# Reordering the last down products, the norm sums and the table turns between two layers of a hybrid backbone

## What was changed

In pass 1 the three pieces of product 2 are made together, then the three of product 4. The sums of the new h of set 1 go behind the second block row of product 4. The used-counts of the down weights follow: each block of pass 1 is free once product 4 has used it. In layer 1 the down sum for set 0 goes behind step 3 of quarter 0, the eight sums of the new h of set 0 go one behind each step of quarter 1, the second table's turns go ahead of quarter 3, and the turns of U stand together. On ScalarE the copy of quarter 0 goes ahead of the squares of set 0, and the copies and the spreading of the second table go ahead of the copy of quarter 3.

```diff
             if n in (2, 4):
-                return 14 * FU + 12 * NG + (2 if n == 2 else 4)
+                return 14 * FU + 12 * NG + (1 if n == 2 else 1 + len(ROWS))
...
-                        used.append(("ffn_p", 14 * FU + 12 * NG + (1, 3, 4)[s] if p else 14 * FU + 14 * s + 14))
+                        used.append(("ffn_p", down_made(1, 2) + s + 1 if p else 14 * FU + 14 * s + 14))
...
                 down_root(0, 0)
+                early_tokens()
                 next_squares(0)
-                early_tokens()
                 down_root(0, 1)
...
                     copy_t1(2)
+                    spread_in(l, 0, 1, range(4, 8))
                     copy_t1(3)
-                    copy_w(l, 0, 1, range(4, 8))
                     for i in range(8):
                         copy_u(l, i)
                     copy_r(0, 0, range(4, 8))
                     copy_x(0)
-                    spread_b(l, 0, 1)
...
-                def second(s, between=lambda k: None):
+                bank_free(1, 2)
+                for s, (r0, n) in enumerate(ROWS):
+                    a12 = blocks(1, s)[1]
                     for k in range(r0, r0 + n):
                         for m in range(2):
                             last = part(2, k, m, a12[:, k - r0, P * m:P * m + P], by_half(hid[:, FU + k, :])[:, 0])
                         if k == FU - 1:
                             last.then_inc(sem("ffn_p"), 1)
-                        between(k)
-                def fourth(s):
+                        if k == 2:
+                            down_sum(1)
+                bank_free(1, 4)
+                pe.wait_ge(sem("ffn_s"), down_summed(1, NG - 1, 8))
+                for s, (r0, n) in enumerate(ROWS):
+                    a22 = blocks(1, s)[3]
                     for k in range(r0, r0 + n):
                         for m in range(2):
                             last = part(4, k, m, a22[:, k - r0, P * m:P * m + P], by_half(hid[:, k, :])[:, 1])
-                    last.then_inc(sem("ffn_p"), 1)
-                def late_mean(k):
-                    if k == 2:
-                        down_sum(1)
-                bank_free(1, 2)
-                second(0, late_mean)
-                bank_free(1, 4)
-                pe.wait_ge(sem("ffn_s"), down_summed(1, NG - 1, 8))
-                fourth(0)
-                second(1)
-                second(2)
-                for i in range(KC):
-                    next_sum(1, i)
-                fourth(1)
-                fourth(2)
+                        if k == r0 + n - 1:
+                            last.then_inc(sem("ffn_p"), 1)
+                        if k == 1:
+                            for i in range(KC):
+                                next_sum(1, i)
...
                     def first_mean(k):
-                        if k == 1:
+                        if k == 3:
                             down_sum(0)
-                    def first_sum(k):
-                        for i in range(KC) if k == 5 else ():
-                            next_sum(0, i)
                     project_half(0, first_mean)
-                    project_half(1, first_sum)
+                    project_half(1, lambda k: next_sum(0, k))
                     turn_in(l, 0, 0, range(4, 8))
                     project_half(2)
+                    turn_in(l, 0, 1, range(4, 8))
                     project_half(3)
-                    turn_in(l, 0, 1, range(4, 8))
                     for i in range(4):
+                        turn_u(i)
+                    for i in range(4, 8):
                         turn_u(i)
                     pe.wait_ge(sem("w_copied"), 24)
                     respond(l, 0, 0, range(4, 8))
-                    for i in range(4, 8):
-                        turn_u(i)
                     states(0)
```

More of the change, by code:

```diff
@@ L1705, in strassen_down @@
                                 turn_c(1, (g - 1,))
-                def second(s, between=lambda k: None):
-                    a12, (r0, n) = blocks(1, s)[1], ROWS[s]
+                bank_free(1, 2)
+                for s, (r0, n) in enumerate(ROWS):
+                    a12 = blocks(1, s)[1]
                     for k in range(r0, r0 + n):
@@ L1714, in second @@
                             last.then_inc(sem("ffn_p"), 1)
-                        between(k)
-                def fourth(s):
-                    a22, (r0, n) = blocks(1, s)[3], ROWS[s]
+                        if k == 2:
[4 more added lines that the diff above has]
+                    a22 = blocks(1, s)[3]
                     for k in range(r0, r0 + n):
```

## The program it belongs to

```python
f_lat = modulate(rmsnorm(h_lat, g_pre_ffn[l]), mod_lat[3], mod_lat[4])
ffn = lambda h, i=i: swiglu(h, ffn_w_gate[i], ffn_w_up[i], ffn_w_down[i])
h_lat = h_lat + mod_lat[5] * rmsnorm(ffn(f_lat), g_post_ffn[l])
...
# the next layer
a_lat = modulate(rmsnorm(h_lat, g_pre_mix[l]), mod_lat[0], mod_lat[1])
p_lat = a_lat @ w_in
...
b_bar = ((lam_bar - 1.0) / lam)[..., None] * b
s_ctx = diag_scan(lam_bar, jnp.einsum('blgh,gph->blgp', ug_ctx, b_bar), None, reverse)
```

## Baseline

| what | value |
|---|---|
| median of 3 runs | 1667.8 us (1666.36 to 1669.04) |
| profiled execution, its own time | 1667.8 us |
| its span, first to last instruction | 1666.1 us |
| TensorE busy in the span | 1591.3 us (96%) |
| VectorE / ScalarE busy | 703.0 us (42%) / 375.8 us (23%) |
| mean granted TensorE clock | 0.991 |
| TensorE busy, 763 to 785 us / 799 to 814 us | 22.00 / 9.86 us |
| ScalarE busy, 799 to 814 us | 14.36 us |
| DMA moved, 1020 to 1200 us | 409 GB/s |

### Profiler output for the unedited kernel

The page is one execution under the profiler, slowest core; times in us unless marked ns, Lnnn a source line. Parts: engine busy times, 40 slices in busy tenths (PEclk is TensorE's granted clock), DMA queues, the critical chain, the costliest instruction groups (busy, mean ns, idle before and its releaser), DMA issues.

```text
span 1666.1 us, 26910 instructions
## 1 busy us (share of the span) xinstructions
PE 1591.3 (96%) x11354; PEld 963.6 (58%) x11354; DVE 703.0 (42%) x1657; ACT 375.8 (23%) x841; POOL 80.5 (5%) x156
## 2 busy tenths in 40 slices
PE   6999999989999999999898999899999999999997
PEld 3655456868888888885676545334344443334344
DVE  4987983574544456877589360000010001000101
ACT  4333543321111010015756522100000000000002
POOL 2210100000000003000003100000000000000000
PEclk9999999999999999999999999999999999999999
DMA  8503553235536515204144389999999999999995
GB/s 320 168 8 121 208 147 101 85 116 153 152 108 195 148 42 127 89 3 150 57 125 112 92 344 388 413 415 407 407 412 414 408 405 411 414 409 406 411 412 211
DMA packets 170839, 396.41 MB, mean 238 GB/s; under 512 B 34499, under 2 KB 93483, under 8 KB 153562
## 3 DMA queue, kind: packets, MB, share of 16 engines
q1 hardware_dynamic: 165344, 391.23, 63.6%
q0 software_dynamic: 4112, 3.34, 1.3%
q10 hardware_dynamic: 1258, 0.07, 0.0%
HBM read 389.36 MB, written 1.05 MB: 234 GB/s over the span
## 4 chain that ended last, share of the span: by engine, by line
PE 82%; DMA 8%; DVE 5%; ACT 2%; SPq 1%; issue 1%; ACTq 0%; DVEq 0%
PE ps L1362 80%; DMA arena<-in_moe_w_up_dram 4%; PE ps L1365 2%; DMA arena<-in_moe_w_down_dram 2%; DMA arena<-in_w_in_dram 1%; DMA arena<-in_moe_w_gate_dram 1%; SPq L705 1%; DVE arena L2743 1%; ACT work L866 0%; ACT work L865 0%; DVE work L2418 0%; DVE work L2420 0%; DVE work L2423 0%; DVE norms L2421 0%; DVE norms L2569 0%
## 5 line engine op out<-in xcount | busy, mean ns | idle before, releaser
L1362 PE MATMUL ps<-arena,work 128*32 128x256 f32 (+6 forms) x4572 | 605.5, 480 | 13.9 <-DMA arena<-in_moe_w_up_dram 7.7
L1362 PEld LDWEIGHTS ps<-arena,work 128*32 128x32 f32 (+2 forms) x4572 | 271.4, 125 | 318.4 <-issue 249.3
L1362 PE MATMUL ps<-arena 128*128 128x256 f32 (+2 forms) x1152 | 289.7, 479 | 5.7 <-DMA arena<-in_w_in_dram 4.7
L1362 PEld LDWEIGHTS ps<-arena 128*128 128x128 f32 (+1 forms) x1152 | 185.9, 185 | 99.6 <-issue 72.3
L1362 PE MATMUL ps<-work 128*64 128x64 f32 (+11 forms) x2300 | 222.1, 323 | 12.7 <-DVE work L2991 6.7
L3222 DVE TENSOR_TENSOR work<-work,ps 128x768 f32<-128x768 f32 (+4 forms) x26 | 18.6, 726 | 510.4 <-PE ps L1362 510.4
L1362 PEld LDWEIGHTS ps<-work 128*64 128x64 f32 (+5 forms) x2300 | 156.2, 150 | 71.3 <-issue 53.6
L1362 PE MATMUL ps<-work,arena 128*128 128x256 f32 (+1 forms) x588 | 126.5, 367 | 0.0
L1282 ACT ACTIVATE work<-ps 128x512 f32<-128x512 f32 (+3 forms) x35 | 17.7, 505 | 444.8 <-PE ps L1365 444.8
L1362 PEld LDWEIGHTS ps<-work,arena 128*128 128x128 f32 (+1 forms) x588 | 103.2, 190 | 13.4
L1362 PE MATMUL ps<-apad,dg 64*64 64x512 f32 (+1 forms) x384 | 69.2, 500 | 9.0 <-ACT dg L874 5.9
(11 more groups left out here) (438 smaller groups left out, 1392.8 us busy)
## 6 DMA issues: line engine op xcount, KB each, us to landing
arena<-in_moe_w_down_dram SPq DMA_DIRECT2D x66, 1024.0 KB, 17.2
arena<-in_moe_w_up_dram SPq DMA_DIRECT2D x54, 1024.0 KB, 18.4
arena<-in_w_ada_dram SPq DMA_DIRECT2D x23, 2048.0 KB
arena<-in_moe_w_gate_dram SPq DMA_DIRECT2D x46, 1024.0 KB, 15.8
arena<-in_moe_w_up_dram SPq DMA_DIRECT2D x26, 768.0 KB, 16.9
arena<-in_moe_w_gate_dram SPq DMA_DIRECT2D x22, 768.0 KB, 15.8
norms<-in_moe_w_down_dram SPq DMA_DIRECT2D x13, 1024.0 KB, 16.8
arena<-in_w_in_dram SPq DMA_DIRECT2D x6, 2048.0 KB
```

The lines of the kernel that those rows point to most:

```text
L1362: return pe.matmul(o, lhs, rhs, start=start, stop=stop)
```

## Timing with the edit

The edit cost 0.87% of the run time.

The changed kernel takes 1682.17 us against 1668.42 us for the kernel before, both medians of six runs: 13.8 us slower, a quotient of 1.0082. The ratio over all recorded runs, 31 of them of the changed kernel with a median of 1682.83 us, is 1.0087, with a 95% interval of 1.0076 to 1.0098. The forecast was 1677.5 us, 9.7 us above the 1667.8 us that were the median before at that time, in a range that ended at 1681.

What follows compares the result with a forecast made beforehand. TensorE, nearly always busy between layer 0's down products and layer 1's state matmuls, held at the end by ScalarE; state matmuls near 824 against 813.91, about +10 us in sum, gave 1677.5 us, range 1671 to 1681, slower 0.92.

Steps and rivals of the forecast that it cites:

- The block of w_in lands late: End of the down product: slot free at 757.2, block lands near 764.6 where TensorE wants it at 763.3; 1.3 us.
- The first square is late, behind ScalarE's copy of quarter 0: ScalarE copies the first token quarter (2.39 us) before the squares, so squares TensorE needs come about 2 us late.
- Each change between projection steps and sums costs (a break): Eight sums between single steps: seven more pairs of breaks, about 0.18 us on either side, up to 2.5 us.
- The sums come last: The last sum ended at 781.5 with two projection steps still to come; now it is last: 1.9 us.
- The table comes 14.1 us after the sums: Second input table ready 14.1 us after the sums' end of about 788, so near 802, ahead of the last quarter's projection.
- Turns, quarter 3, copies of U: Behind the table: 2.0 us turns, 7.0 projection, 2.4 copies, 10.6 to last copy of U; state matmuls near 824.
- ScalarE's chain was forecast 2.1 us shorter: Four copies of the second input table go ahead of the last token copy, out of the state matmuls' 4.38 us wait.
- What follows shifts along: TensorE to 851, VectorE to 917, then the expert weights asked for only after routing shift with the delay.

## Review

### Why the prediction had the direction right and the size too small

The main cause of the 13.8 us is the order of work on TensorE, which goes through this stage in a fixed order. Two moves in it cost about 6 us each. First, the eight sums of the squared new h for token set 0 were spread one behind each step of quarter 1 of the input projection, and end 8.3 us later (789.8 in place of 781.5). With these sums and the down sum put back alone, the changed kernel went from 1682.17 to 1675.85 us. Second, the turns (transposes) of the second input table were put ahead of quarter 3, where TensorE waits 3.77 us for that table while quarter 3 stands behind it. With the turns put back alone, together with ScalarE's copies that belong to them, the changed kernel took 1676.20 us; with them moved alone, the kernel before took 1674.04 in place of 1668.20 us, so this part costs its 5.8 us without the late sums too. The order of the down products put back alone took 1680.63 us, 1.5 us less, which is not clear of the noise. The three gains, 6.3, 6.0 and 1.5 us, add up to the loss; ScalarE's copy ahead of the squares acts through the late sums and is not counted beside them.

In the trace the end of quarter 3 has moved by 15.3 us: 8.3 for the late sums, 3.77 for the wait and 3.28 for the turns, which used to lie behind quarter 3 while ScalarE was still copying. A new wait of 1.72 us ahead of quarter 2, for the shifted tokens, takes the place of the two projection steps that used to stand there. The matmuls of the states start 14.4 us later, and 13.1 us are left at the fourth gate. Step by step:

- **The block of w_in lands late.** Forecast 1.3 us of waiting, worked out from the block row at which its slot comes free. Measured 1.85 us, and the matmuls of quarter 0 start at 765.39 against 763.3, 2.1 us later. The request came at 757.53, where it was forecast within 0.4 us, but TensorE could start on the block 7.9 us after it and not 7.2. With the down products put back the wait vanished.
- **The first square is late, behind ScalarE's copy of quarter 0.** Forecast about 2 us, measured 2.09; with the squares ahead of the copy the wait was gone.
- **Each change between projection steps and sums costs (a break).** Forecast up to 2.5 us from the lengths of the runs before. Measured: eight sums and seven steps from 777.54 to 789.66, 12.1 us, where before eight sums in one run took 3.65 and a step in a run 0.87, 9.75 in all. That is 2.4 us, or 0.34 for every further change to 128-column sums and back to steps in 32-column tiles. The Trainium skill, TensorEngine Tiling (Array Packing), section Key Properties, says that changing the tiling mode drains the engine; the trace agrees with it, with 0.34 us for each pair.
- **The sums come last.** Forecast 1.9 us for the two steps that used to follow them, measured 1.7. The four delays of 2.1, 2.1, 2.4 and 1.7 us make the 8.3. The four terms as forecast and the old 781.5 make 789.2, and measured was 789.8, but the forecast went on with "about 788". This is the first step that failed: it took 1.2 us less than its own terms, as if the breaks cost half of their bound, and they cost 2.4 us of the 2.5.
- **The table comes 14.1 us after the sums.** Measured 14.1 us (803.96).
- **Turns, quarter 3, copies of U.** Forecast 2.0 us of turns, 7.0 of quarter 3, 2.4 for ScalarE's copy of it and 10.6 up to the last copy of the turned tokens (U), 22 us; measured from the table to the state matmuls, 24.4. The turns took 3.28 us: TensorE came out of a 3.77 us wait, and the granted clock behind it was 0.52, nearly the lower of its two levels. The first turn of U, behind a 2.51 us wait, took 0.97 us in place of about 0.5, at a granted clock of 0.61, and from the copy to the last copy of U it was 11.3 us. This is the second step that failed: of the 2.4 us missing, 1.3 are the turns and 0.5 the first turn of U. The waits were counted, but the durations behind them were taken from rows at the upper clock. The state matmuls started at 828.31 and not at 824.
- **ScalarE's chain was forecast 2.1 us shorter.** Less than half of that arrived: from the end of quarter 3 to the state matmuls it is 13.8 us in place of 14.7. The four table copies of 2.06 us are out of the chain, but they used to cover the first turn of U, for which ScalarE now waits 1.04 us. The forecast had about 0.5 us for this turn in its 10.6. The wait ahead of the state matmuls went from 4.38 to 0.71 us mostly because TensorE reaches it later, 13.1 us behind the end of quarter 3 in place of 10.3, and that by itself gives nothing.
- **The state matmuls.** No term of the forecast. They took 3.95 us in place of 5.26, as they now ran at the upper clock (1.00 granted, 0.72 before), and gave 1.3 us back. That this brought the result nearer to the forecast is luck.
- **What follows shifts along.** The fourth gate moved by 13.1 us, the first request for routed expert weights by 13.2, the end of the span by 14.2. So the stage that the DMA bounds neither took up the delay nor added much to it; the last microsecond is not traced to one cause.

At the state matmuls the miss was 4.3 us: 1.8 at the end of the sums, 1.2 of it from the addition and 0.6 from the block of w_in, and 2.4 behind the table, 1.8 of it at the lower clock. Of the 4.3 us 1.3 came back there, and about 1 us was added behind. The median of the kernel before had also moved up by 0.6 us with more runs. The outcome, 1682.17 us, lay 1.2 us over the end of the range.

### What to carry to other kernels

Ahead of moving a consumer forward on an engine that works in order, find the tick that it waits for in the trace and compare it with the time at which the engine would now arrive: here the table was ready at 795.67 and TensorE would have arrived at 792.3, even before the table itself was made later. A run of sums in another tile shape cost 2.4 us more when it was spread between seven steps, so such work belongs in one run rather than between the steps, if nothing needs its first part early. And where the sum says that TensorE will wait for some microseconds, price the matmuls behind the wait at both levels of the clock: the 16 matmul records of the turns took 1.96 us at a granted clock of 1.00 and 3.28 us behind the wait.

### What the runs showed of the hardware

A wait of about 2 us on TensorE was followed by a lower clock in some profiled executions and not in others. The wait for the first square was 2.09 us long both in the changed kernel and in the one with the down products as before. Behind it the granted clock stayed at 1.00 in the first (777 to 789 us), and fell to 0.62 on average over 774 to 778.5 us in the second, where a step took 1.94 us in place of 1.10. Behind the wait for w_in, 1.85 us long in the changed kernel, four steps of quarter 0 took 3.67 us; behind one of 1.92 us, in the kernel with the squares ahead of the token copy, they took 5.37 us at a granted clock of 0.69 on average. So a part that removed 2.09 us of waiting showed a gain of 0.4 us in a single trace. No run here shows what decides between the two. The Trainium skill, TensorE: Matmul & The Clock Gate, section Part 1: The HAM clock gate, describes the gate as having two levels and its transitions as varying from run to run. The traces agree on the levels, with 0.50 granted in 798 to 803 us of the kernel with the sums as before and 1.00 in 777 to 789 us of the changed one; for the variation they have kernels that differ in one part, and not two executions of one kernel. A difference of 2 us between two kernels of this kind is not settled by one profile.
